# Splitting the block beside each neighbourhood-attention head in two halves on TensorE

### Which function is being tuned?

```python
h = modulate(rmsnorm(x, g_mix), sh1, sc1)
z = h @ w_in[i]
q, k, v = jnp.split(z[..., 3 * C_HYENA:], 3, axis=-1)
...
y_na = neighborhood_attention(to_grid(q, rows), to_grid(k, rows), to_grid(v, rows), kc, vc, na_rpb[i])
y_hy = hyena_mixer(z[..., :3 * C_HYENA], *hy)
x = x + gt1 * (jnp.concatenate([y_hy, y_na], axis=-1) @ w_mix_out[i])
```

```python
v, x1, x2 = jnp.split(z, 3, axis=-1)
y = x1 * long_conv(v, filt[:, 0], skip[0])
y = x2 * long_conv(y, filt[:, 1], skip[1])
```

### What was edited?

`z_block`, `conv_forward` and `conv_back` get an argument for the half: a z block computes its columns f = 0 or 1, a forward transform its real or imaginary part, a backward one its first or second 128 channels. All waits stand in the first half, all signals in the second. The first half is put between `nat_turn(h)` and `nat_scores(h + 1)`, the second between `nat_scores(h + 1)` and `nat_mix(h)`, where the whole block stood. The matmuls, their order inside a block and the work of the other engines are unchanged.

```diff
-            def z_block(i):
...
-                columns_256(6 + i, Z_BANK[i])
+            def z_block(i, f):
+
+                if f == 0:
...
+                w = cut_block("w_in", 6 + i)
+                for k in range(KD):
+                    last = mm3(ps[:, Z_BANK[i], f * T:(f + 1) * T], column_tile(w, k, slice(f * P, (f + 1) * P)), x_all(k),
+                               k == 0, k == KD - 1)
+                if f:
+                    last.then_inc(split_free, 2)
...
+            def conv_forward(s, part):
+
+                if part == 0:
+                    pe.wait_ge(tok_saved, s + 1)
+                    pe.wait_ge(proj_saved.sem, proj_saved.after("w_in", (11, 12, 14, 15)[s]))
+                    if s == 2:
+                        pe.wait_ge(conv_out, 4)
+                    elif s:
+                        pe.wait_ge(conv_y, s)
...
+            def conv_back(s, c):
+
+                if c == 0:
+                    pe.wait_ge(conv_y, s + 1)
+                    if s == 3:
+                        pe.wait_ge(conv_out, 6)
...
+                beside_head(h, 0)
                 if h + 1 < NH:
                     nat_scores(h + 1, 0)
                     nat_scores(h + 1, 1)
-                if h in Z_HEAD:
-                    z_block(Z_HEAD.index(h))
-                elif h in FORWARD_HEAD:
-                    conv_forward(FORWARD_HEAD.index(h))
-                elif h in BACK_HEAD:
-                    conv_back(BACK_HEAD.index(h))
+                beside_head(h, 1)
```

More of the change, by code:

```diff
@@ L1300, in _ @@
                          for t in range(TT)]
-            def z_block(i):
[L1304 to L1313, removed]
-                columns_256(6 + i, Z_BANK[i])
+            def z_block(i, f):
+                if f == 0:
+                    if i == 2:
+                        pe.wait_ge(tok_saved, 2)
+                    elif i == 3:
+                        pe.wait_ge(conv_out, 2)
+                    elif i == 4:
+                        pe.wait_ge(conv_y, 2)
+                    elif i == 5:
+                        pe.wait_ge(tok_saved, 4)
+                    else:
+                        pe.wait_ge(proj_saved.sem, proj_saved.after("w_in", 7 + i))
+                w = cut_block("w_in", 6 + i)
[4 more added lines that the diff above has]
+                    last.then_inc(split_free, 2)
             def conv_turn(s):
@@ L1328, in conv_turn @@
                 last.then_inc(transposed.sem, 1)
[L1330 to L1337, removed]
+            def conv_forward(s, part):
[6 more added lines that the diff above has]
+                        pe.wait_ge(conv_y, s)
+                for f in range(2):
+                    for t in range(TT):
+                        last = mm(ps[:, FORWARD_BANK[s] + part, f * T:(f + 1) * T],
+                                  y_dft[:, part, t, f * P:(f + 1) * P], z_u[:, t, :], start=t == 0, stop=t == TT - 1)
+                if part:
+                    last.then_inc(conv_f, 1)
@@ L1338, in conv_forward @@
+            def conv_back(s, c):
[3 more added lines that the diff above has]
+                        pe.wait_ge(conv_out, 6)
                 for part in range(2):
                     for f in range(2):
-                        for t in range(TT):
-                            last = mm(ps[:, FORWARD_BANK[s] + part, f * T:(f + 1) * T],
-                                      y_dft[:, part, t, f * P:(f + 1) * P], z_u[:, t, :], start=t == 0, stop=t == TT - 1)
@@ L1343, in conv_forward @@
[L1343 to L1355, removed]
+                        last = mm(ps[:, BACK_BANK[s], c * T:(c + 1) * T], z_y[:, part, f, c * P:(c + 1) * P],
+                                  y_dft[:, 2 + part, f, :], start=part == 0 and f == 0, stop=part == 1 and f == 1)
@@ L1357, in nat_scores, with beside_head @@
+                if c:
+                    last.then_inc(conv_t, 1)
+            def beside_head(h, half):
+                if h in Z_HEAD:
+                    z_block(Z_HEAD.index(h), half)
+                elif h in FORWARD_HEAD:
+                    conv_forward(FORWARD_HEAD.index(h), half)
+                elif h in BACK_HEAD:
+                    conv_back(BACK_HEAD.index(h), half)
             def nat_scores(h, it):
```

### Where does the old version spend its time?

One profiled execution on the slowest core, in us unless ns is written; L12 is line 12 of the kernel. 1 busy time (PEld: TensorE's weight loads), 2 busy tenths in 40 slices (PEclk: granted clock), 3 DMA queues, 4 the chain that ended last, 5 costly groups with the idle time before them and its releaser, 6 DMA issues.

```text
span 2513.8 us, 35808 instructions
## 1 busy us (share of the span) xinstructions
PE 2472.4 (98%) x13086; PEld 2092.3 (83%) x13086; DVE 1905.7 (76%) x2267; ACT 1460.0 (58%) x1741; POOL 91.7 (4%) x141
## 2 busy tenths in 40 slices
PE   8999999999999999999999999999999999999997
PEld 8787889999987788888788978888888888888886
DVE  6667876555577776456798468989898989898988
ACT  3455343444445353333544457777777787878786
POOL 0000000000010000010110000000000000000000
PEclk9999999999999999999999999999999999999999
DMA  7556766566568753453798359999999999999995
GB/s 244 166 185 221 252 233 193 171 155 156 149 161 270 252 206 97 102 60 48 281 373 305 117 183 352 349 354 352 356 349 354 349 356 350 355 351 354 349 355 216
DMA packets 289125, 633.34 MB, mean 252 GB/s; under 512 B 10843, under 2 KB 72310, under 8 KB 288705
## 3 DMA queue, kind: packets, MB, share of 16 engines
q1 hardware_dynamic: 268512, 556.83, 63.0%
q0 software_dynamic: 20512, 75.11, 12.0%
HBM read 630.75 MB, written 1.14 MB: 251 GB/s over the span
## 4 chain that ended last, share of the span: by engine, by line
PE 93%; DVE 4%; ACT 1%; issue 1%; DMA 1%; DVEq 0%; SPq 0%; ACTq 0%
PE ps L716 28%; PE ps L718 27%; PE ps L717 27%; PE ps L863 1%; PE ps L1522 1%; DVE w_lo L2166 1%; PE ps L740 1%; PE ps L1353 1%; ACT w_hi L1605 1%; PE ps L1095 1%; PE ps L1110 1%; PE ps L1115 1%; PE ps L1390 1%; PE ps L1374 1%; PE ps L950 1%
## 5 line engine op out<-in xcount | busy, mean ns | idle before, releaser
L2166 DVE TENSOR_TENSOR w_lo<-raw,w_hi 128x1024 fp32r<-128x1024 f32 x722 | 873.7, 1224 | 480.8 <-ACT w_hi L1605 456.7
L1605 ACT ACTIVATE w_hi<-raw 128x1024 fp32r<-128x1024 f32 x722 | 755.3, 1059 | 681.7 <-PE ps L718 669.6
L716 PE MATMUL ps<-w_hi,x_hi 128*128 128x512 f32 (+1 forms) x1936 | 742.7, 384 | 5.6 <-DVE x_lo L2183 3.1
L718 PE MATMUL ps<-w_hi,x_lo 128*128 128x512 f32 (+1 forms) x1936 | 725.6, 375 | 0.0
L717 PE MATMUL ps<-w_lo,x_hi 128*128 128x512 f32 (+1 forms) x1936 | 725.2, 375 | 0.0
L716 PEld LDWEIGHTS ps<-w_hi,x_hi 128*128 128x128 f32 x1936 | 365.8, 189 | 88.5 <-issue 17.1
L718 PEld LDWEIGHTS ps<-w_hi,x_lo 128*128 128x128 f32 x1936 | 365.5, 189 | 66.7
L2166 DVE TENSOR_TENSOR w_lo<-big,w_hi 128x1024 fp32r<-128x1024 f32 x336 | 404.3, 1223 | 19.7
L717 PEld LDWEIGHTS ps<-w_lo,x_hi 128*128 128x128 f32 x1936 | 366.1, 189 | 60.9 <-issue 1.0
L1605 ACT ACTIVATE w_hi<-big 128x1024 fp32r<-128x1024 f32 x336 | 357.8, 1065 | 94.4 <-PE ps L718 94.2
L716 PE MATMUL ps<-w_hi,h_hi 128*128 128x512 f32 x760 | 297.2, 391 | 1.1
(11 more groups left out here) (399 smaller groups left out, 2218.2 us busy)
## 6 DMA issues: line engine op xcount, KB each, us to landing
raw<-in_moe_w SPq DMA_DIRECT2D x170, 1024.0 KB, 5.2
big<-in_moe_w SPq DMA_DIRECT2D x168, 1024.0 KB, 5.3
big<-in_w_ada POOLq DMA_DIRECT2D x48, 1024.0 KB, 7.5
raw<-in_ffn_w_up SPq DMA_DIRECT2D x44, 1024.0 KB, 5.3
raw<-in_attn_w_in SPq DMA_DIRECT2D x36, 1024.0 KB, 5.0
raw<-in_ffn_w SPq DMA_DIRECT2D x33, 1024.0 KB, 7.4
raw<-in_ret_w_in SPq DMA_DIRECT2D x24, 1024.0 KB, 5.1
raw<-in_ffn_w_down SPq DMA_DIRECT2D x22, 1024.0 KB, 5.0
```

Source lines behind the costliest of these rows:

```text
L716: mm(dst, lhs[0], rhs[0], start=start, stop=False)
L718: return mm(dst, lhs[1], rhs[0], start=False, stop=stop)
L1605: nc.scalar.activation(w_hi[:, m % SPLIT, :], raw(SLOT_OF[b])[:, h * HALF:(h + 1) * HALF], ACT.Copy).then_inc(hi_ready, 1)
L2166: V.tensor_tensor(w_lo[:, m % SPLIT, :], raw(SLOT_OF[b])[:, h * HALF:(h + 1) * HALF], w_hi[:, m % SPLIT, :].bitcast(F32), ALU.subtract).th ...
```

### How long did it take before?

| | |
|---|---|
| median of three runs | 2515.39 us (2509.74 to 2515.49) |
| the profiled execution | 2515.61 us, its span 2513.8 us |
| mean granted clock of TensorE | 0.984 |
| PE busy | 2472.4 us, 98% |
| VectorE busy | 1905.7 us, 76% |
| ScalarE busy | 1460.0 us, 58% |
| the sixteen heads | about 1036 to 1191 us |

### What happened to the run time?

The kernel needs nearly the same time, 0.42% more.

| | before | after |
|---|---|---|
| median of 15 runs each | 2513.05 us (2507.83 to 2515.49) | 2519.28 us (2515.42 to 2541.86) |
| ratio | | 1.0042, 95% interval 1.0031 to 1.0053 |
| profiled execution | 2515.61 us, span 2513.8, clock 0.984 | 2541.86 us, span 2540.0, clock 0.978 |

The kernel became slower by 0.42%, 10.6 us of 2513 by the ratio (7.8 to 13.3), 6.2 us or 0.25% by the medians. The two differ because the ratio goes by all runs, and four of the change's fifteen took over 2523 us. The forecast was +6.95 us, 2522.3, with a range of 2514 to 2529. By the ratio the result lies just on the slow side of the bound of 0.3%, for which 0.43 stood, not inside, for which 0.49 stood; by the medians it lies inside.

The account below looks back on a forecast made before the run. The prediction took TensorE's own queue to bound the heads. Waits of +8.55 us and clock of -1.6 gave +6.95 us on a median of 2515.39, so 2522.3 us, range 2514.0 to 2529.0.

Parts of the forecast that it names:

- PE's own queue: Heads, 1000 to 1200 us: TensorE's in-order queue is the bound; reordering can remove at most about one microsecond of wait.
- The two falls: Low-clock stretches at 1051.1 and 1085.2 us, 6.7 and 6.8 us long, expected to vanish with the split.
- The four waits: Block waits in heads 0, 2, 9, 13 come before the scores: +2.4, +2.35, +2.4, +1.4, sum +8.55 us.
- the delay reaches the end whole: After 1200 us PE is nearly always busy, so a delay made in the heads is not made up.
- Heads 3 and 10: Their blocks wait for tok_saved, covered by the turn's eight transposes; no cost, tenths if head 10's thin cover goes.
- exp behind half a block: Exp of the next head's scores hides behind half a block and mix; taken as 0, up to 1.3 us in heads 4, 7, 11.
- Changes between kinds of matmul: One more change of matmul kind per head; bounds -1.3 and +1.3 us, taken as 0.
- The clock: Clock falls in the heads: two long ones cost 6.8 instead of 8.4 us, -1.6; ends -6.75 and +5.2.
- Rival 1: Clock falls at every new idle, four falls of 6.8 us: +13.75, 2529.1 us; chance 0.25.
- rival 2: Falls go and none come, apart from head 0's short one: +1.8, 2517.2 us; chance 0.20.

Follow-up runs that it names:

- e1: The changed kernel, but blocks of heads 0, 2, 9 and 13 whole behind the scores, the other ten split; ratio 1.0002 to the kernel before.
- e2: The changed kernel, but only the blocks of heads 0, 2, 9 and 13 split, the other ten whole behind the scores; ratio 1.0050 to the kernel before.
- e3: The kernel before, no block split, only the blocks' waits moved ahead of the scores; ratio 1.0090 to the kernel before.
- e5: The changed kernel with the convolution's taps (z_middle, z_sides) done before the next weight block is cut; ratio 1.0016 to the kernel before.
- e6: The changed kernel with both halves of each block ahead of the scores; 2543.42 us, ratio 1.0128 to the kernel before.
- e4: The changed kernel with unused 128x512 matmuls filling the waits in heads 0, 2, 9 and 13; ratio 1.0030 to the kernel before.
- e7: The changed kernel with unused 128x128 transposes filling the waits in heads 0, 2, 9 and 13; ratio 1.0017 to the kernel before.
- e9: The changed kernel with z_sides before the weights' cut, heads 0 and 13 unsplit, unused matmuls in heads 14 and 15; ratio 1.0001 to the kernel before.
- e10: The kernel before with z_sides before the weights' cut and unused matmuls in heads 14 and 15, no block split; 2508.21 us, ratio 0.9987.
- e8: The kernel before with six unused 128x512 matmuls each in heads 14 and 15; ratio 0.9993 to the kernel before.

### Why was the prediction right, and where it was off?

- That PE's own queue bounds the heads and no wait could be won: right. The two falls that the split was to remove were all that could be gained. It did remove them, but the clock's cost as a whole did not sink: e1 cuts ten of the quiet stretches, and 33.5 us stand against 33.7.
- The four waits: right one by one. Idle foretold 3.7, 2.5, 2.7, 1.4 us, measured 3.60, 2.31, 2.71, 1.27; +8.55 foretold, 10.5 - 2.1 = +8.4 measured. e1 and e2 show that these four heads carry the loss, e3 that it is the waits' place and not the block's, e5 that taking away the cause of two of them takes their share.
- That the delay reaches the end whole: right, 1322.8 us from the end of the heads to the end of the span on both sides.
- Heads 3 and 10, and exp behind half a block: right, no wait there. The cover was wider than I thought: in e6 mix(h) alone still hides the exp.
- Changes between kinds of matmul, taken as 0 between -1.3 and +1.3: right, 6.60 against 6.61 us in head 5.
- The clock, taken as -1.6: the term that failed, in sign too. Over the fifteen runs it was 10.6 - 8.4 = +2.2 us (-0.6 to +4.9), and +2.3 to +3.5 by the clocks on record; in the profiled execution +17. I had let two falls of before count as 6.75 us that the split removes with nothing in their place, and had priced a new fall as 6.8 us long because before had none longer at a block. What the runs showed instead: the falls of the change's profile begin at three of the four new waits and last up to 34 us, and with these waits filled (e4, e7) the clock costs 8 to 9 us less. But idle decides it neither way: the same idle at heads 2 and 13 of e2 brought no fall, the falls of before at 1051 and 1085 had no idle in front, and the fills push the cost below that of the kernel before. What makes a fall in one execution stays open. This term moved the ratio over the bound.
- The range held because the waits alone, +8.4 us, lie in it. That the median, 2519.28, comes within 3 us of the 2522.3 is in part luck: a clock term of the wrong sign meets a baseline whose median was 2.3 us lower over fifteen runs than over three.
- Rival 1's mechanism, falls at the new idle, is what the one profile shows, with other sizes. The median run holds less of it: 2519.28 us lies between rival 2 and the forecast.

### What carries over to other kernels?

When a block of work is split or moved on an in-order queue, its waits move with it; look up for each when it is met, and count what stood in front of it as added time where it had been the cover. Four of fourteen places carried the whole cost here, and a look at when each wait was met against the end of the turn tells which. A wait of TensorE can cost more than its length: the same 8.4 us of waits came to 0.42% with the split and 0.90% without, and the difference is clock. Filling the waits with useless matmuls did no worse than idling (1.0030) or better (1.0017), and not having them is best (e1, e9 and e10). One profile doesn't tell the clock's share; the mean clock of all runs does.

### What did the runs show of the hardware that I had not expected?

- The clock's low stretches can be long: 34 us at 0.50 from 1187, in which PE was busy for 32.9 of 33.9 us [the rows after]. Before, the longest in the heads was 10.1.
- The longest idle (3.6 us at head 0, behind wide matmuls) brought no fall in the change's profile, but in e3's there was one, 10.2 us from 1040. Idle of 2.3, 2.7 and 1.3 us behind mix and transposes came with falls in the change's, while in e2's the same 2.3 and 1.3 us did not, and behind e5's 1.3 us at head 13 (to 1170.8) the clock stayed up until 1183.5, in head 15.
- Transposes kept the clock up as well as 512-column matmuls did (27.9 us of clock in e7, 28.9 in e4).
- Twelve matmuls in the two heads without a block won some 4.6 us of clock (e8, 30.3 against 34.9).
- The ratio spreads with the clock: of the change's fifteen runs those with a mean clock of 0.986 or 0.987 took 2515.42 to 2521.58 us, those with 0.983 or 0.984 2523.57 to 2528.17.
